# Order of a weighted-sum piece, the scores and the transposes in the prompt attention of a decoder step

### What does this kernel compute?

```python
s = jnp.einsum('bqhd,bkhd->bhqk', q, k) * (1.0 / math.sqrt(HEAD_DIM))
decay = cq[..., :, None] - ck[..., None, :]        # cumulative log forget gates
s = jnp.where(k_pos <= q_pos, s + decay, -inf)     # causal
p = jax.nn.softmax(s, axis=-1)
o = jnp.einsum('bhqk,bkhd->bqhd', p, v)
```

### Which lines change?

In a step of TensorE's loop that has a piece of the weighted sum, the order was scores, transposes, piece; it becomes scores, piece, transposes. Each piece moves to the next step: the piece of the first four blocks from step 4 to step 5 of the head, the two pieces of the last four from steps 0 and 2 of the next head to its steps 1 and 3. The instructions themselves, their number and the programs of the other engines stay as they are.

```diff
             for n in range(NBLK):
                 if n + 3 < NBLK:
                     score(n + 3)
+                if n % NQ == 5:
+                    weigh(n - 2, 0, 4)
+                elif n % NQ in (1, 3) and n >= NQ:
+                    weigh(n - n % NQ - 1, 2 * (n % NQ) - 2, 2 * (n % NQ) + 2)
                 turn(n)
-                if n % NQ == 4:
-                    weigh(n - 1, 0, 4)
-                elif n % NQ in (0, 2) and n >= NQ:
-                    weigh(n - n % NQ - 1, 2 * (n % NQ), 2 * (n % NQ) + 4)
                 if n == 14:
```

### What did one profiled run look like?

The page is one execution under the profiler, slowest core; times in us unless marked ns, Lnnn a source line. Parts: engine busy times, 40 slices in busy tenths (PEclk is TensorE's granted clock), DMA queues, the critical chain, the costliest instruction groups (busy, mean ns, idle before and its releaser), DMA issues.

```text
span 2284.2 us, 36474 instructions
## 1 busy us (share of the span) xinstructions
PE 2243.3 (98%) x14290; PEld 2084.0 (91%) x14290; DVE 1037.1 (45%) x1758; ACT 576.3 (25%) x1264; POOL 613.7 (27%) x445
## 2 busy tenths in 40 slices
PE   8999999999999999999999999999999999999999
PEld 8999999999999977776776776999999999999999
DVE  7942332433323676542237888335333433324332
ACT  5420110110101343332236777322110100101101
POOL 6233333333333522100000112353333332222240
PEclk9999999999999999999999999999999999999999
DMA  5111111111111124444455655011111111111112
GB/s 151 43 47 47 47 47 47 47 47 46 44 46 45 64 78 150 142 135 154 162 167 134 136 121 117 28 39 46 46 46 47 47 47 46 47 47 47 47 56 76
DMA packets 195561, 169.96 MB, mean 74 GB/s; under 512 B 28785, under 2 KB 169121, under 8 KB 195400
## 3 DMA queue, kind: packets, MB, share of 16 engines
q1 hardware_dynamic: 155493, 141.50, 21.4%
q10 hardware_dynamic: 39914, 26.23, 3.7%
HBM read 137.55 MB, written 30.50 MB: 74 GB/s over the span
## 4 chain that ended last, share of the span: by engine, by line
PE 87%; DVE 8%; ACT 2%; issue 2%; DMA 1%; SPq 0%; DVEq 0%; ACTq 0%
PE ps L366 35%; PE ps L631 29%; PE ps L821 13%; DVE stat L1658 3%; PE ps L493 2%; ACT pT L1642 1%; PE ps L1593 1%; DVE p_lo L1666 1%; PE ps L1841 1%; DVE tmp_b L443 1%; PE ps L837 1%; PE ps L1315 1%; PE ps L1295 1%; DMA k_b<-cum_dram 1%; PE ps L1337 1%
## 5 line engine op out<-in xcount | busy, mean ns | idle before, releaser
L366 PE MATMUL ps<-xn_hi,w_lo 128*128 128x352 f32 x1528 | 494.9, 324 | 3.6 <-DVE h L709 2.8
L366 PE MATMUL ps<-xn_lo,w_hi 128*128 128x352 f32 x1528 | 489.8, 321 | 0.0
L366 PE MATMUL ps<-xn_hi,w_hi 128*128 128x352 f32 x1528 | 489.6, 320 | 0.0
L631 PE MATMUL ps<-hid_hi,w_lo 128*128 128x352 f32 x1440 | 464.5, 323 | 0.0
L631 PE MATMUL ps<-hid_lo,w_hi 128*128 128x352 f32 x1440 | 461.9, 321 | 0.0
L631 PE MATMUL ps<-hid_hi,w_hi 128*128 128x352 f32 x1440 | 461.4, 320 | 0.0
L333 POOL CAST w_hi<-w_raw 128x1024 fp32r<-128x1024 f32 x132 | 139.2, 1054 | 994.1 <-issue 505.0
L709 DVE TENSOR_TENSOR h<-ps,h 128x352 f32<-128x352 f32 x360 | 185.8, 522 | 413.1 <-PE ps L631 413.1
L670 ACT ACTIVATE tmp_b<-tmp_a 128x352 f32<-128x352 f32 x192 | 94.9, 498 | 1075.6 <-DVE tmp_a L692 1075.6
L335 POOL TENSOR_TENSOR w_lo<-w_raw,w_hi 128x1024 fp32r<-128x1024 f32 x132 | 319.1, 2417 | 10.6
L366 PEld LDWEIGHTS ps<-xn_hi,w_lo 128*128 128x128 f32 x1528 | 286.6, 188 | 6.6 <-DVE h L709 4.0
(11 more groups left out here) (260 smaller groups left out, 2821.3 us busy)
## 6 DMA issues: line engine op xcount, KB each, us to landing
w_raw<-in_w_up SPq DMA_DIRECT2D x64, 512.0 KB, 4.0
w_raw<-in_w_down SPq DMA_DIRECT2D x60, 512.0 KB, 3.3
out<-tok_out ACTq DMA_DIRECT2D x32, 256.0 KB, 2.1
qk_dram<-turn_hi ACTq DMA_DIRECT2D x32, 256.0 KB, 2.4
qk_dram<-turn_lo ACTq DMA_DIRECT2D x32, 256.0 KB, 2.9
k_page<-in_cache_k SPq DMA_DIRECT2D x32, 256.0 KB, 3.2
v_page<-in_cache_v SPq DMA_DIRECT2D x16, 512.0 KB, 8.4
q_a<-qk_dram SPq DMA_DIRECT2D x32, 256.0 KB
```

The lines of the kernel that those rows point to most:

```text
L366: last = pe.matmul(ps[:, bank, 0:CH], w, x(k, c), start=(k == 0 and i == 0), stop=(k == nk - 1 and i == 2))
L631: last = pe.matmul(ps[:, NC * (dm % 2) + c, 0:CH], w, x, start=(k == 0 and i == 0), stop=(k == GT - 1 and i == 2))
```

### How fast was the old version?

| | before |
|---|---|
| time, median of 3 | 2286.4 us (2285.26 to 2287.8) |
| the profiled execution's own time | 2286.17 us |
| its span | 2284.2 us |
| TensorE matmul busy in the span | 2243.3 us (98%) |
| VectorE busy in the span | 1037.1 us (45%) |
| ScalarE busy in the span | 576.3 us (25%) |
| scores of the prompt attention in the trace | 1186.5 to 1431.9 us |
| 1300 to 1350 us: TensorE, VectorE, ScalarE busy | 47.90, 41.22, 36.98 us of 50 |

### Faster or slower?

Run time went up by 0.61%.

The changed kernel took 2301.76 us (median of 5 runs, 2299.41 to 2304.13) beside 2287.12 us before (5 runs): a ratio of 1.0061, 95% interval 1.005 to 1.0071. It is 14.6 us slower.

A forecast was written before the change was run, and what follows sets the result against it. No engine is full; a loop with VectorE the busiest link behind TensorE's sequence sets the pace. The copy's 0.5 us slip plus 0.1 us for first scores makes 0.6 us for each of 15 heads, 9 us more: 2295 us, range 2277 to 2304.

The forecast's parts named there:

- The 0.83 us that VectorE waited before the maxima of 640 keys go: Prompt attention: scores of 640 keys no longer stand behind the old head's first piece, so VectorE's 0.83 us wait goes.
- The copy starts 0.5 us later: VectorE's copy of the second piece's sum starts about 0.5 us later; the maxima of 896 keys slip by as much.
- let TensorE save 0.2 us ahead of the piece: TensorE saves about 0.2 us before the second piece, which otherwise ends near 1308.4 behind the scores of 896 keys.
- 0.1 us a head for the next head's first scores, which wait for the exponentials: Next head's first scores now stand ahead of the first four blocks' piece, which filled their wait: 0.1 us added, an estimate.
- A faster kernel if the copy's wait were absorbed later in the head and the 0.83 us stayed won, 2274 us: Faster case in the attention heads: VectorE's copy wait absorbed, 15 x 0.83 us won, 2274 us; chance of faster 0.27.
- the 12 us: The faster case's gain in the attention: VectorE's 0.83 us kept in each of 15 heads, 12 us.
- The rivals: Theories of the experiments, without chances: TensorE's hold before the next head's first scores; ScalarE starved by transposes behind the pieces.

### Why was the prediction right, and which terms it mis-sized?

The forecast was slower, 2295 us in a range of 2277 to 2304; measured were 2301.76 us against 2287.12, or 14.6 us more where 9 were forecast. Direction and mechanism held; two sizes were too small.

**The main cause.** The second piece of the weighted sum of a head's last four blocks now stands behind the scores of 896 keys in TensorE's order. VectorE still has the copy of that sum ahead of the maxima of 896 keys, and so waits for the piece, 1.28 and 0.69 us in turn from head to head, while the scores that it could reduce are ready. With the two pieces of the last four blocks alone put back the copy didn't wait, and the kernel took 2292.47 us: 9.3 of the 14.6 us came back. The other 5 us are the price of the late piece of the first four blocks: it used to fill TensorE's wait for the exponentials, and now stands behind that wait.

With copy and maxima swapped on VectorE instead, and every piece as late as in the change, the kernel took 2288.03 us, 1.0004 of the time before (0.9995 to 1.0013): 13.7 of the 14.6 us came back. The swap frees the maxima of the wait and also of the copy's own 0.87 us. It isn't a gain of its own: in the kernel before it cost 9.5 us.

| kernel | two heads, us | against before | time, us |
|---|---|---|---|
| before | 30.15 | | 2287.1 |
| only the last four blocks' pieces late | 31.54 | +1.39 | 2302.35 |
| only the first four blocks' piece late | 30.82 | +0.67 | 2292.47 |
| both late (the change) | 32.20 | +2.05 | 2301.76 |
| both late, copy behind the maxima | 30.35 | +0.20 | 2288.03 |
| before, copy behind the maxima | 31.35 | +1.20 | 2296.53 |

The column of two heads is the distance between the maxima of 1024 keys of one head and of the next but one, in heads that TensorE ran at 2.4 GHz throughout. The parts add up: 1.39 and 0.67 make 2.06, and 2.05 was found. Over 15 heads the periods give the measured differences within 1 us, except in the second row, where they would give about 10 us and 15.1 were measured; its trace has stretches at 1.2 GHz.

**Point by point.**

- *The 0.83 us that VectorE waited before the maxima of 640 keys go.* Right: those maxima no longer wait. VectorE spent the gain at the copy, as was said: it arrived early and waited. In every second head most of it went ahead of that, into a longer quotient (see the last section).
- *The copy starts 0.5 us later.* Mis-sized: 0.70 us a head (half of 1.39). Counted from the copy before it, the copy of the late sum started 4.67 us on in the kernel before and 5.41 after, 0.74 in one head. The forecast let TensorE save 0.2 us ahead of the piece; it saved next to nothing: counted from that same earlier copy, the scores of 896 keys ended 5.33 us on before, and the piece behind them 5.32 after. And the forecast started the copy at the very end of the piece, where the trace has it 0.09 us behind.
- *0.1 us a head for the next head's first scores, which wait for the exponentials.* Mis-sized: 0.33 us a head, 0.67 in every second one. With only the first four blocks' piece late the kernel took 2292.47 us, 1.0026 of before (1.0016 to 1.0036). The scores are held, the piece follows, and the transposes of block 5 come too late for ScalarE.
- *A faster kernel if the copy's wait were absorbed later in the head and the 0.83 us stayed won, 2274 us.* It wasn't absorbed: the maxima of 896 keys follow the copy directly, and their exponentials free the banks for the next head. Even with the copy's wait out of the way and the first four blocks' piece put back the kernel took 2286.46 us, 0.9996 of before (0.9987 to 1.0005), so that the 12 us weren't there to win in this order either; two heads took 0.25 us less, some 2 us over all heads, inside the spread of the times.

**The rivals.** TensorE's wait for the exponentials of 896 keys is the largest new wait, 13.7 us in 180, against 10.5 for the copy. Taken away (the piece of the first four put back), it gave 0.66 us back in two heads and nothing in the time, 2302.35 us. It fell to 6.9 us by itself with the pieces of the last four put back, and to 2.5 once the copy stood behind the maxima: about half of it is what the copy's wait passed on. That the transposes stand behind the pieces wasn't the cause either: with the late pieces behind the transposes and the first four's put back, ScalarE waited for transposes 8.8 us in 180 instead of 35.0, and the kernel took 2303.89 us.

**In order.** All this rests on engines that take their instructions in the order written; in the kernel after the scores of 896 keys were ready at 1310.99 us, and VectorE began their maxima at 1313.10, behind the copy. The Trainium skill, on the page "PSUM — Partial Sum Buffer", section "Engine vs sequencer instructions", states that the queues of ScalarE, VectorE and GpSimd are strictly first in, first out; by that rule the ready maxima can't pass the waiting copy, and the trace agrees with it by those 2.1 us.

Left open is why the kernel with only the last four blocks' pieces late measured 15.1 us and not the 10 of its periods. Its trace is of the fastest run, 11.6 us above the time before: about 10 by its periods, and 1.4 in one head that took 16.82 instead of 15.40 us, with transposes at 1.2 GHz. Its slower runs have the lower mean clock, 0.993 to 0.994 against 0.996, and a trace at 0.993, of the kernel with the late pieces behind the transposes, has three such heads of 16.8 to 16.9 us. So two or three more of them would make up the 15.1 us, an estimate; no run took those stretches away. Not run either was the new order within a step, scores, piece, transposes, with the pieces in their old steps.

### What carries over to other kernels?

When work is reordered on one engine, look at who consumes it: a copy that waited for nothing becomes a wait, and whatever stands behind it on its in-order engine slips. The same swap of copy and maxima won 13.7 us with one TensorE order and lost 9.5 with the other, so such orders are tuned as pairs. And the largest new wait need not be the main cause: measure the loop's period with each part of the change alone. Here the periods of the parts added up (1.39 and 0.67 against 2.05 us), and the waits didn't.

### What did the runs show of the hardware?

The heads take two lengths in turn, 15.47 and 14.68 us before the change. VectorE's quotients of 768 keys differ between them, 1.22 and 0.62 us. Two heads of the kernel after, with GpSimd's subtraction in the first:

```profile
1297.78 1.27 POOL L1707 TENSOR_TENSOR o_lo<-oT,o_hi 128x512 fp32r<-128x512 f32 x1
...
1298.25 1.21 DVE L1666 TENSOR_SCALAR p_lo<-p_lo,stat 128x768 f32<-128x768 f32 x1
...
1314.28 0.62 DVE L1666 TENSOR_SCALAR p_lo<-p_lo,stat 128x768 f32<-128x768 f32 x1
```

The same instruction takes 0.62 us alone and 1.21 beside the subtraction, and ends 0.41 us after it. The Trainium skill, on the page "SBUF — State Buffer", section "SBUF: two separate sides", states that VectorE and GpSimd share a pair of ports, and that, where a VectorE instruction needs that pair (in a mode with two ports, or with two inputs from SBUF), whichever of the two engines starts first holds it for its whole instruction while the other is blocked. These rows agree with it; they don't show which mode the quotients ran in. The delay also bears on TensorE's wait before the next head's scores: with it the exponentials of 1024 keys come late in any case and hide the late transposes, without it ScalarE waits 0.52 us for them. That fits a wait that costs time in every second head only; no run took the subtraction away.

In the same heads GpSimd subtracts once before, and there the change itself moved a quotient into its way. Before, VectorE waited 0.83 us for the scores of 640 keys, and the quotient of 512 keys began when that subtraction was nearly over:

```profile
1289.23 1.27 POOL L1707 TENSOR_TENSOR o_lo<-oT,o_hi 128x512 fp32r<-128x512 f32 x1
...
1290.23 0.55 DVE L1666 TENSOR_SCALAR p_lo<-p_lo,stat 128x512 f32<-128x512 f32 x1
```

After, with that wait gone, it begins 0.2 us behind the subtraction's start:

```profile
1292.37 1.28 POOL L1707 TENSOR_TENSOR o_lo<-oT,o_hi 128x512 fp32r<-128x512 f32 x1
...
1292.57 1.36 DVE L1666 TENSOR_SCALAR p_lo<-p_lo,stat 128x512 f32<-128x512 f32 x1
```

So in every second head 0.81 of the 0.83 us gained went into this quotient. It took 1.36 us as well in the kernel with the first four's piece put back and the copy behind the maxima: there the heads with it took 15.45 us (15.47 before the change) and the others 14.45 (14.68), so that all that was won was won where there is no subtraction. That this is why the 0.83 us brought so little is argued, not shown.

The granted clock: with only the last four blocks' pieces late, TensorE ran behind an idle 1.41 us at 1.2 GHz in one head (0.51 granted), and at 2.4 GHz (1.00) behind the same idle time in another head of the same execution.
